# FFN token buffers moved by 128 bytes, and the down projection's first weights loaded and split inside the FFN stage

## What was changed

The edge buffer grows from 24 to 56 elements (96 to 224 bytes), which moves every buffer on the right by 128 bytes. The raw weights and the high and low weights of the FFN and of stage_down become one set, allocated ahead of wo1 and shared by wo1, the FFN and stage_down. SyncE loads the first two slices of the down weights into it during the FFN. In the FFN's last tile, once the last gate matmul has ended, ScalarE rounds the first slice into the gate's high weights and GpSimd subtracts for the low ones; stage_down's first step uses them as they are. Its second slice is loaded already and is split in stage_down. The FFN's squares get no buffer of their own any more: they lie in the first rows of the hidden buffer, which are written later.

```diff
@@ -132,11 +132,9 @@
 
 
 
-    def __init__(self, ctx, inner, nc, name, tiles, used):
+    def __init__(self, ctx, nc, name, used, raw, hi, lo):
         self.loaded0, self.loaded1, self.hi_made, self.lo_made = sems(ctx, nc, name, "w_in0 w_in1 w_hi w_lo")
-        self.raw = buffer(inner, nc, name + "_w", [P, 2, tiles, P])
-        self.hi = buffer(inner, nc, name + "_w_hi", [P, 2, tiles, P], F32R)
-        self.lo = buffer(inner, nc, name + "_w_lo", [P, 2, tiles, P], F32R)
+        self.raw, self.hi, self.lo = raw, hi, lo
         self.used = used
 
     def load(self, sp, n, s, source):
@@ -1191,7 +1189,7 @@
     return A[FFN_WEIGHTS[e]][0].rearrange("(k p) n -> p k n", p=P)
 
 
-def stage_project(nc, ctx, A, K, bank, name, weights, tiles_in, x, y, acc, splits, h, h_load, raw, w_in):
+def stage_project(nc, ctx, A, K, bank, name, weights, tiles_in, x, y, acc, splits, h, h_load, raw, w_in, out_raw, wh, wl):
 
     mm, kept, squared, added, h_in0, h_in1 = sems(ctx, nc, name, "mm kept squared added h_in0 h_in1")
     h_in = (h_in0, h_in1)
@@ -1199,7 +1197,7 @@
     cols = splits[-1][0] + splits[-1][1]
     ns = len(splits)
     with ExitStack() as inner:
-        wt = Weights(ctx, inner, nc, name, tiles_in, mm)
+        wt = Weights(ctx, nc, name, mm, out_raw, wh, wl)
         sq = buffer(inner, nc, name + "_sq", [P, 2, cols])
         block = inner.enter_context(nc.Block())
 
@@ -1284,14 +1282,14 @@
                     pool.tensor_tensor(acc[:, :], acc[:, :], sq[:, n % 2, :], ALU.add).then_inc(added, 1)
 
 
-def stage_ffn(nc, ctx, A, K, bank, y, acc, h, h_store, u, inner_, raw, w_in):
+def stage_ffn(nc, ctx, A, K, bank, y, acc, h, h_store, u, inner_, raw, w_in, wh, wl, down_raw, down_in):
 
 
 
     (hi_g, hi_u, lo_g, lo_u, first_lo, gmm, umm, g_kept, conv1, conv2, conv3, gelu_made, weighed, inner_made, logs, rstd_made, scaled,
-     h_made, sq_made, sq_used, u_hi, u_lo, logs2, rstd2, stored) = sems(
+     h_made, sq_made, sq_used, u_hi, u_lo, logs2, rstd2, stored, down_hi) = sems(
         ctx, nc, "f", "hi_g hi_u lo_g lo_u first_lo gmm umm g_kept conv1 conv2 conv3 gelu_made weighed inner_made logs rstd_made scaled "
-        "h_made sq_made sq_used u_hi u_lo logs2 rstd2 stored")
+        "h_made sq_made sq_used u_hi u_lo logs2 rstd2 stored down_hi")
     hi_made, lo_made = (hi_g, hi_u), (lo_g, lo_u)
     vec, ones, eps = K["vec"], K["ones"], K["eps"]
     sources = [ffn_source(A, e) for e in range(2)]
@@ -1300,10 +1298,8 @@
     after = [vec[:, VEC["ffn_pre"] + k:VEC["ffn_pre"] + k + 1] for k in range(KD)]
     uh, ul = u
     with ExitStack() as inner:
-        wh = buffer(inner, nc, "f_w_hi", [P, 2, KD, P], F32R)
-        wl = buffer(inner, nc, "f_w_lo", [P, 2, KD, P], F32R)
         g = buffer(inner, nc, "f_gate", [P, LIVE])
-        sq = buffer(inner, nc, "f_sq", [P, 2, LIVE])
+        sq = inner_[:, :, :].rearrange("p k t -> p (k t)")[:, 0:2 * LIVE].rearrange("p (s t) -> p s t", s=2)
         block = inner.enter_context(nc.Block())
         rstd, token = g, acc
 
@@ -1317,6 +1313,8 @@
             for k in range(0, KD, 2):
                 sp.wait_ge(h_made, k + 2)
                 sp.dma_start(h_store[:, k:k + 2, :], h[:, k:k + 2, :]).then_inc(stored, 16)
+            for s in range(2):
+                sp.dma_start(down_raw[:, s, :], A["ffn_w_down"][0][s * P:(s + 1) * P, :]).then_inc(down_in[s], 16)
             with sp.Fori(2, KF) as n:
                 load(n)
 
@@ -1329,6 +1327,8 @@
                 for e in range(2):
                     pool.wait_ge(hi_made[e], n + 1)
                     pool.tensor_tensor(wl[:, e, :, :], raw[:, e, :, :], wh[:, e, :, :], ALU.subtract).then_inc(lo_made[e], 1)
+            pool.wait_ge(down_hi, 1)
+            pool.tensor_tensor(wl[:, 0, :, :].rearrange("p k n -> p (k n)"), down_raw[:, 0, :], wh[:, 0, :, :].rearrange("p k n -> p (k n)"), ALU.subtract)
 
         @block.tensor
         def _(pe):
@@ -1402,6 +1402,9 @@
             act.preload_act_table(ACT.Gelu_apprx_tanh)
             with act.Fori(0, KF - 1) as n:
                 step(n, True)
+            act.wait_ge(gmm, KF)
+            act.wait_ge(down_in[0], 16)
+            act.copy(wh[:, 0, :, :].rearrange("p k n -> p (k n)"), down_raw[:, 0, :]).then_inc(down_hi, 1)
             step(KF - 1, False)
 
         @block.vector
@@ -1466,20 +1469,16 @@
                     tile(2 * i + s, s)
 
 
-def stage_down(nc, ctx, A, K, bank, hidden, y, acc, h, h_load):
-
-
-
-
-    w0, w1, hi_made, lo_made, used, mm, kept, squared, added, h_in = sems(
-        ctx, nc, "d", "w0 w1 hi_made lo_made used mm kept squared added h_in")
-    w_in = (w0, w1)
+def stage_down(nc, ctx, A, K, bank, hidden, y, acc, h, h_load, raw, w_in, wh, wl):
+
+
+
+
+    hi_made, lo_made, used, mm, kept, squared, added, h_in = sems(
+        ctx, nc, "d", "hi_made lo_made used mm kept squared added h_in")
     w = A["ffn_w_down"][0]
     PAIRS_K = KF // 2
     with ExitStack() as inner:
-        raw = buffer(inner, nc, "d_raw", [P, 2, D])
-        wh = buffer(inner, nc, "d_w_hi", [P, 2, D], F32R)
-        wl = buffer(inner, nc, "d_w_lo", [P, 2, D], F32R)
         xh = buffer(inner, nc, "d_x_hi", [P, 2, BANK], F32R)
         xl = buffer(inner, nc, "d_x_lo", [P, 2, BANK], F32R)
         sqs = buffer(inner, nc, "d_sq", [P, 4, BANK])
@@ -1488,7 +1487,7 @@
         @block.sync
         def _(sp):
             for half in range(2):
-                with sp.Fori(0, PAIRS_K) as i:
+                with sp.Fori(1 - half, PAIRS_K) as i:
                     for s in range(2):
                         sp.wait_ge(lo_made, free(KF * half + 2 * i + s))
                         sp.dma_start(raw[:, s, :], w[ds((2 * i + s) * P, P), :]).then_inc(w_in[s], 16)
@@ -1535,17 +1534,20 @@
         def _(dve):
             dve.sem_inc(lo_made, 2)
 
-            def low(half, k, s):
+            def low(half, k, s, made=False):
                 dve.wait_ge(hi_made, KF * half + k + 1)
                 part = hidden[:, ds(k, 1), half * BANK:(half + 1) * BANK].rearrange("p a t -> p (a t)")
-                dve.tensor_tensor(wl[:, s, :], raw[:, s, :], wh[:, s, :], ALU.subtract)
+                if not made:
+                    dve.tensor_tensor(wl[:, s, :], raw[:, s, :], wh[:, s, :], ALU.subtract)
                 dve.tensor_tensor(xl[:, s, :], part, xh[:, s, :], ALU.subtract).then_inc(lo_made, 1)
 
             def keep(half):
                 for j in range(KD):
                     dve.wait_ge(mm, KD * half + j + 1)
                     dve.tensor_copy(y[j][:, half * BANK:(half + 1) * BANK], bank[j][:, :]).then_inc(kept, 1)
-            with dve.Fori(0, PAIRS_K) as i:
+            low(0, 0, 0, True)
+            low(0, 1, 1)
+            with dve.Fori(1, PAIRS_K) as i:
                 for s in range(2):
                     low(0, 2 * i + s, s)
             low(1, 0, 0)
@@ -1558,10 +1560,11 @@
 
         @block.scalar
         def _(act):
-            def high(half, k, s, n_in):
-                act.wait_ge(w_in[s], 16 * n_in)
+            def high(half, k, s, n_in, made=False):
                 act.wait_ge(used, free(KF * half + k))
-                act.copy(wh[:, s, :], raw[:, s, :])
+                if not made:
+                    act.wait_ge(w_in[s], 16 * n_in)
+                    act.copy(wh[:, s, :], raw[:, s, :])
                 part = hidden[:, ds(k, 1), half * BANK:(half + 1) * BANK].rearrange("p a t -> p (a t)")
                 act.copy(xh[:, s, :], part).then_inc(hi_made, 1)
 
@@ -1572,7 +1575,9 @@
                     if n >= 4:
                         act.wait_ge(added, n - 3)
                     act.activation(sqs[:, n % 4, :], y[j][:, half * BANK:(half + 1) * BANK], ACT.Square).then_inc(squared, 1)
-            with act.Fori(0, PAIRS_K) as i:
+            high(0, 0, 0, 1, True)
+            high(0, 1, 1, 1)
+            with act.Fori(1, PAIRS_K) as i:
                 for s in range(2):
                     high(0, 2 * i + s, s, i + 1)
             high(1, 0, 0, PAIRS_K + 1)
@@ -3535,7 +3540,7 @@
     y_d = nc.dram_tensor("y_scratch", [2 * SEQ + P, D], F32).ap()
     with ExitStack() as ctx:
         K = constants(ctx, nc)
-        buffer(ctx, nc, "edge", [P, LINE - 8], side="right")
+        buffer(ctx, nc, "edge", [P, 2 * LINE - 8], side="right")
         bank = [ctx.enter_context(nc.psum_tensor(f"bank{j}", [P, BANK], F32)) for j in range(8)]
         before = nc.snapshot_sems()
         with ExitStack() as gated:
@@ -3565,6 +3570,9 @@
             stage_branches(nc, ctx, A, K, bank, o, sig_d, pool_d, op, zl, z, tiles_of(zh), pooled)
         with ExitStack() as ffn:
             hidden = buffer(ffn, nc, "hidden", [P, KF, SEQ])
+            wh, wl = (buffer(ffn, nc, n, [P, 2, KD, P], F32R) for n in ("f_w_hi", "f_w_lo"))
+            down_raw = buffer(ffn, nc, "d_raw", [P, 2, D])
+            down_in = sems(ctx, nc, "d", "w_in0 w_in1")
             with ExitStack() as squared:
                 flat, size = hidden[:, :, :].rearrange("p k t -> p (k t)"), KD * LIVE
```

(7 more changed lines are left out.)

## The program it belongs to

```python
h = h + rmsnorm(z @ w_out[l], mix_norm_post[l])                      # stage_project, "wo1"
u = rmsnorm(h, ffn_norm_pre[l])                                      # stage_ffn
gt = causal_dwconv(u @ ffn_w_gate[l], ffn_conv_w[l], ffn_conv_b[l])  # gate: 342-column matmuls
y = (jax.nn.gelu(gt, approximate=True) * (u @ ffn_w_up[l])) @ ffn_w_down[l]  # up: 512 columns; stage_down
h = h + rmsnorm(y, ffn_norm_post[l])
```

## Baseline

| what | value |
|---|---|
| median of three runs | 2998.55 us (2994.99 to 3000.08) |
| the profiled execution's own time | 3001.69 us |
| its span | 3000.0 us |
| TensorE matmul busy, whole span | 2771.5 us, 92% |
| VectorE, ScalarE, GpSimd busy | 1679.4 us, 1185.1 us, 512.6 us |
| mean granted TensorE clock | 0.96 |
| stretch 800 to 1300 us (FFN tiles) | TensorE busy 494.35 us of 500, clock 0.99 |
| stretch 1312 to 1335 us (FFN into down) | TensorE busy 14.09 us of 23, clock 0.78 |
| stretch 1335 to 1560 us (down) | TensorE busy 220.19 us of 225, clock 0.98 |

### Its profile

How to read it: one execution, slowest core, us unless ns; L and a number is a source line. 1 busy time by engine, 2 the same in 40 slices (tenths; PEclk the granted TensorE clock), 3 DMA queues, 4 the chain that set the end, 5 groups by cost and what they waited for, 6 DMA issues and landing times. The chain is left out here.

```text
span 3000.0 us, 38389 instructions
## 1 busy us (share of the span) xinstructions
PE 2771.5 (92%) x14590; PEld 2417.3 (81%) x14590; DVE 1679.4 (56%) x2114; ACT 1185.1 (40%) x1714; POOL 512.6 (17%) x298
## 2 busy tenths in 40 slices
PE   9989999898899999989998999898999499999993
PEld 7989999798788998978776889666776388888883
DVE  5357654361444344333434732665533699999996
ACT  4343333321311111112334212554432377777774
POOL 3000000003121221200100000002610134444441
PEclk9999999999999999999998999999999699999997
DMA  5342332343111111113423121112302399999996
GB/s 193 101 128 92 106 95 72 120 124 126 70 43 49 49 42 49 49 49 98 142 76 106 43 57 64 36 50 85 112 25 106 140 398 419 416 412 416 416 415 241
DMA packets 244298, 436.92 MB, mean 146 GB/s; under 512 B 21698, under 2 KB 180690, under 8 KB 218594
## 3 DMA queue, kind: packets, MB, share of 16 engines
q1 hardware_dynamic: 234690, 400.88, 37.2%
q0 software_dynamic: 9504, 34.61, 2.9%
HBM read 375.54 MB, written 59.90 MB: 145 GB/s over the span
## 5 line engine op out<-in xcount | busy, mean ns | idle before, releaser
L3451 DVE TENSOR_TENSOR k_w_lo<-k_raw,k_w_hi 128x2048 fp32r<-128x2048 f32 x192 | 433.4, 2289 | 41.0 <-ACT k_w_hi L3387 37.4
L3387 ACT CAST k_w_hi<-k_raw 128x2048 fp32r<-128x2048 f32 x192 | 362.9, 1910 | 67.1 <-PE bank L3307 41.3
L120 PE MATMUL bank<-u_ffn_hi,f_w_hi 128*128 128x342 f32 (+1 forms) x840 | 294.1, 350 | 5.7 <-POOL f_w_lo L1331 5.7
L122 PE MATMUL bank<-u_ffn_hi,f_w_lo 128*128 128x342 f32 (+1 forms) x840 | 294.5, 351 | 0.0
L121 PE MATMUL bank<-u_ffn_lo,f_w_hi 128*128 128x342 f32 (+1 forms) x840 | 294.1, 350 | 0.0
L120 PE MATMUL bank<-u_hi,p_w_hi 128*128 128x342 f32 (+2 forms) x720 | 236.7, 329 | 8.9 <-DVEq L880 6.0
L121 PE MATMUL bank<-u_lo,p_w_hi 128*128 128x342 f32 (+2 forms) x720 | 231.1, 321 | 0.0
L122 PE MATMUL bank<-u_hi,p_w_lo 128*128 128x342 f32 (+2 forms) x720 | 230.8, 321 | 0.0
L3305 PE MATMUL bank<-k_w_hi,k_x_hi 128*128 128x512 f32 x512 | 203.8, 398 | 5.4 <-DVE k_x_lo L3457 5.1
L3307 PE MATMUL bank<-k_w_hi,k_x_lo 128*128 128x512 f32 x512 | 200.6, 392 | 0.0
L3306 PE MATMUL bank<-k_w_lo,k_x_hi 128*128 128x512 f32 x512 | 200.3, 391 | 0.0
(11 more groups left out here) (564 smaller groups left out, 6752.7 us busy)
## 6 DMA issues: line engine op xcount, KB each, us to landing
k_raw<-in_w_e_gate_dram SPq DMA_DIRECT2D x64, 1024.0 KB, 7.0
k_raw<-in_w_e_up_dram SPq DMA_DIRECT2D x64, 1024.0 KB, 7.6
k_raw<-in_w_e_down_dram SPq DMA_DIRECT2D x64, 1024.0 KB, 8.1
d_raw<-in_ffn_w_down_dram SPq DMA_DIRECT2D x44, 512.0 KB, 3.3
p_w<-in_w_in_dram SPq DMA_DIRECT2D x34, 512.0 KB, 4.3
f_raw<-in_ffn_w_gate_dram SPq DMA_DIRECT2D x22, 512.0 KB, 3.7
f_raw<-in_ffn_w_up_dram SPq DMA_DIRECT2D x22, 512.0 KB, 3.7
gate_scratch<-g_out SPq DMA_DIRECT2D x20, 513.0 KB, 6.2
```

What stands on the lines that cost most here:

```text
L120: pe.matmul(out, wh[:, t, :], xh[t][:, c:c + n], start=t == 0, stop=False)
L122: m = pe.matmul(out, wl[:, t, :], xh[t][:, c:c + n], start=False, stop=t == tiles - 1)
L3387: act.copy(wh[:, q, :], raw[:, r, :]).then_inc(hi_made, 1)
L3451: dve.tensor_tensor(wl[:, q, :], raw[:, r, :], wh[:, q, :], ALU.subtract).then_inc(lo_made, 1)
```

## Measured

Run time stayed within half a per cent, down by 0.4%.

The changed kernel takes 2984.75 us in the median of five runs (2981.8 to 2990.51), the kernel before 2998.55 us in five runs beside it (2994.99 to 3003.55). The ratio is 0.996, 95% interval 0.9943 to 0.9977: 13.8 us less by the medians, 7 to 17 us by the interval. The profiled execution of the changed kernel is the slowest of its five, 2990.51 us with a span of 2988.8 us, so its trace shows only 11.2 us of difference.

A forecast was written before the change was run, and what follows sets the result against it. TensorE was taken to set the end at both places on the path. The gains 5.6 + 5.8 + 1 = 12.4 us, taken from 2998.5, gave 2986 us, with 2979 to 2994 us in 8 of 10 cases.

The forecast's parts named there:

- the load and split of the down projection's first weight slice: Between FFN and down projection: load and first split move under the last up matmuls, so TensorE starts 5.6 us earlier.
- the 128 bytes: FFN up matmuls: tokens get the weights' remainder modulo 256; 1,056 matmuls win 0.0055 us each, 5.8 us.
- The 1,584 gate matmuls: FFN gate matmuls: they start at other remainders than the up matmuls; counted as a gain of 1 us.
- the clock: First down matmuls at half clock: with 3.5 us of rest instead of 9 some might go; nothing counted.
- The way to a slower kernel that had been named: Gate and wo1 matmuls lose 11.9 us, up matmuls win nothing: near 3005 us; slower by over 0.2%: 0.04.

## Afterwards

### Why the prediction was right

The kernel takes 2984.75 us where 2986 us had been forecast and 2998.55 us were measured before: it became faster through the two effects that had been forecast. TensorE rests 5.7 us less between the FFN and the down projection, and the FFN's matmuls start closer together, 6.2 us over 21 tiles. Each was shown alone.

First, the load and split of the down projection's first weight slice were taken to leave ScalarE's and VectorE's path after the FFN's end, and so to shorten TensorE's rest of 8.91 us by 5.6. The rest measured 3.17 us, 5.7 us less. With only the early load and no early split it was 5.25 us, so the load was worth 3.7 us and the split 2.1. With the joined buffers alone and the 128 bytes undone the kernel took 2992.06 us against 3000.71 us (ratio 0.9974, interval 0.9965 to 0.9984).

Second, the 128 bytes were taken to give the FFN's up matmuls the rate of a stage whose operands share a remainder modulo 256: 0.227 us for one and not 0.233, 5.8 us for 1,056 of them. They came to 0.2276 from 0.2323 us, 5.0 us: read over only three starts, to 0.01 us, the gain of one matmul had come out as 0.0055 us and is 0.0047. The 1,584 gate matmuls, counted at 1 us, went from 0.1576 to 0.1565 us, 1.7 us. That the two errors nearly cancel is luck. These rates give 6.7 us for 22 tiles, 6.4 for the 21 tiles between the gate's first and last evacuation, where 6.2 us was measured (470.3 to 464.1 us). With the edge buffer alone changed, which moves the tokens by 128 bytes, the FFN took the same 464.1 us and the kernel 2990.73 us against 3000.71 us (ratio 0.997, interval 0.9958 to 0.9982). That remainder was an inference from one comparison of two stages when it was made. It was tested by moving the weights by 128 bytes and leaving the tokens: the up matmuls again started 0.2276 us apart. By the buffers' addresses both operands then start at remainder 128, both at 0 in the changed kernel, and the tokens at 128 with the weights at 0 in the kernel before. So the tokens' own place does not decide; tokens and weights at one remainder give the shorter distance, at either of the two. Tokens at 0 with weights at 128 was not run.

The Trainium skill, "TensorE: Matmul & The Clock Gate", section "Back-to-back issue gap", gives an isolated distance of N / 2.4 + 2.5 ns; for 512 columns that is an estimate of 215.8 ns. The traces show 227.6 ns at the better placement and 232.3 ns at the other, and these decide. The Trainium skill, "SBUF — State Buffer", section "SBUF: two separate sides", says that TensorE has ports of its own there and never waits on another engine for them. The 5 ns here come without any change in what the other engines do, which agrees; what causes them was not measured.

The term that was sized short was the clock: that the shorter rest might also save half-clock matmuls had been named, and nothing counted for it. TensorE's granted clock falls to its 1.2 GHz level around the rest: its mean over the 23 us from the FFN's end was 0.78 before and 0.93 after. After 8.91 us of rest it was there at the first matmul, and 13 distances were long, 5.7 us in all; after 3.17 us the first two matmuls were still faster and only 8 were long, 3.4 us. From the first matmul to the 25th it took 8.22 us before and 7.20 us after. The other two kernels with a rest of 3.2 us (the joined buffers alone, and the weights moved in place of the tokens) took 7.19 and 7.22 us; the edge alone, with a rest of 9.0 us, took 7.90, and the early load without the early split, with 5.25 us, took 8.04. So about 0.7 to 1.0 us comes from the shorter rest.

The whole down projection is 3.1 us shorter in the pair of traces (249.1 to 246.1 us). Only that 1.0 us is shown to come from the change. Another 1.9 us lie between the projection's two halves, where TensorE waits for VectorE to copy results out: from the first half's last start to the 49th of the second it took 18.6 us before and 16.7 after, with a wait of 4.5 and then 3.7 us and half-clock matmuls behind it. That stretch goes its own way in every trace: 17.1 us with just the edge moved, whose down projection is unchanged, 18.3 with the joined buffers alone, 15.3 without the early split and 16.0 with the weights moved. It is therefore not counted as an effect of the change. From the 25th start to the end of the first half all six traces take the same 114.0 us. The sum of what is shown is 5.7 + 6.2 + 1.0 = 12.9 us, beside 13.8 us (7 to 17 by the interval); the times of whole runs cannot tell these sums apart.

The way to a slower kernel that had been named, other matmuls losing where the right side moves, did not come about. The gate's distance fell, and the 576 matmuls of the projection ahead of the FFN run from the first start to the last in 92.6 us before and 92.4 us after. A few others did lose: the 288 matmuls of o by b_w, at 628 to 676 us, went from 0.1567 to 0.1574 us, 0.2 us in all. Differences ahead of the FFN are those of executions: its gate was first evacuated at 831.7 us before and 834.2 us after, but at 830.5 us in the kernel without the early split, which differs from the changed one only behind that point.

### What to carry to other kernels

When two stages stand back to back and the second begins with a load, ask which transfers and which preparations of its first operands need nothing of the first stage's output: here that was 5.7 of TensorE's 8.9 us of rest at the seam, and it fit under matmuls that ran anyway. A stage in which TensorE is always busy can still have several microseconds in it; read the distance between neighbours' starts, compare it with the same shape in another stage, and where they differ the places of weights and tokens to each other are a cause to try. Read the distance over dozens of starts, since three of them gave 0.0055 us here for a gain of 0.0047. Change such a placement alone, once for each operand and once for both, since only that tells a relation from a place.

### What was unexpected in the hardware

- A shift of one operand by 128 bytes changed the distance of 512-column matmuls by 2.0% (0.2323 to 0.2276 us), and shifting the other operand in its place did the same. For 342 columns, whose three splits start at differing remainders, it was 0.7% (0.1576 to 0.1565 us). Other shifts were not tried.
- A rest of 3.17 us was still followed by half-clock matmuls, but not at once: the first two distances were 0.34 and 0.23 us, the next eight about 0.43 us. The clock fell while TensorE was working again. In the two other kernels with a rest of 3.2 us the long distances began after two and after five others.
- The length of the rest alone does not decide whether half-clock matmuls follow. Between the halves of the down projection a rest of 2.38 us (the kernel without the early split) was followed by seven of them, and one of 3.09 us (the kernel with the weights moved) by none.
- The kernel with the weights moved in place of the tokens was 5.7 us below the changed kernel's median in its single run; in its trace the stretch from the first ka-by-qa matmul to the last, at 1844 to 2003 us, is 158.7 us, where the five other traces have 161.4 to 164.5 us. One run does not say whether the placement or the execution did that; it is left open.
